# Two-layer encoder with MoE: small tensors loaded as rows and turned or spread on TensorE

### What does this kernel compute?

```python
for l in range(DEPTH):
    h = rmsnorm(x, norm_mix[l])
    proj = h @ w_in[l]
    da_q, da_k, da_v, c_q, c_kv, k_rope = jnp.split(proj, IN_SPLITS, axis=-1)
    da_q, da_k = apply_rope(da_q, cos_da, sin_da), apply_rope(da_k, cos_da, sin_da)
    lam = exp(sum(lq1[l] * lk1[l])) - exp(sum(lq2[l] * lk2[l])) + lambda_init
    o_da = diff_attention(da_q, da_k, da_v, lam)
    o_da = rmsnorm(o_da, da_subln[l], SUBLN_EPS) * (1.0 - lambda_init)
    q = rmsnorm(c_q, mla_q_norm[l]) @ mla_w_uq[l]
    kv = rmsnorm(c_kv, mla_kv_norm[l]) @ mla_w_ukv[l]
    ...
    o_ml = softmax_attention(q, k, v_ml, MLA_QK_DIM ** -0.5)
    x = x + jnp.concatenate([o_da, o_ml], axis=-1) @ w_out[l]
    h = rmsnorm(x, norm_ffn[l])
    x = x + (swiglu(h, ...) if l % 2 == 0 else moe_swiglu(h, ...))
return rmsnorm(x, norm_final)
```

### Which lines change?

The weights of the sub-norm and of the latents are no longer spread over 128 partitions by transfers. They are loaded as rows beside the norm weights, turned by the same transpose into columns of `gain_cols`, and applied per partition after the transposes of the latents and of the head outputs. The lambda vectors are loaded on one partition; the difference of the exponentials is spread by a product with a row of ones, which TensorE does after unit 7. Positions are loaded as two rows and turned on TensorE. Both halves of x are loaded first by the sync queue, and the five gain loads are issued by the ScalarE queue. The chain of positions, angles, sines, dots and exponential is placed ahead of the splits of units 4 and 5. The last stores are one per 128 tokens instead of two, and the order at the end changes. TensorE does six spare products before the first transpose.

```diff
+NORM_ROWS = 2 * DEPTH * KC
+Q_ROWS, KV_ROWS, SUB_ROWS = DEPTH * Q_RANK // P, DEPTH * KV_RANK // P, DEPTH
+GAIN_ROWS = NORM_ROWS + Q_ROWS + KV_ROWS + SUB_ROWS
...
-            def load_rows(l):
-                sp.dma_start(latent_gain[:, 0:Q_RANK], mla_q_norm[l:l + 1].to_broadcast([P, Q_RANK])).then_inc(small_loaded, 16)
-                sp.dma_start(latent_gain[:, Q_RANK:], mla_kv_norm[l:l + 1].to_broadcast([P, KV_RANK])).then_inc(small_loaded, 16)
-                sp.dma_start(sub_gain[:, :], da_subln[l:l + 1].to_broadcast([P, DA_V])).then_inc(small_loaded, 16)
-
             def load_start():
-                sp.dma_start(pos_i[:, :], positions.rearrange("o (t p) -> p (o t)", p=P),
-                             allow_slow_non_contiguous=True).then_inc(rope_in, 16)
+                sp.dma_start(pos_i[:, :], positions.rearrange("o (t p) -> (o t) p", p=P)).then_inc(rope_in, 16)
                 sp.dma_start(freq[:, :], freqs.to_broadcast([P, FREQS])).then_inc(rope_in, 16)
                 for i, vec in enumerate((lq1, lk1, lq2, lk2)):
-                    sp.dma_start(lam_vecs[:, i, :, :], vec.unsqueeze(0).to_broadcast([P, DEPTH, DA_DIM])).then_inc(lam_in, 16)
+                    sp.dma_start(lam_vecs[:, i, :, :], vec.unsqueeze(0)).then_inc(lam_in, 16)
...
                     if l == 0 and n == 0:
                         load_first()
+                        load_start()
                     else:
                         load(place, n, w_in_v[l, :, :, at:at + cols], cols)
-                    if l == 0 and n == 1:
-                        load_start()
-                        load_rows(0)
                     if l == 0 and n == 2:
                         load_small(0)
                     if l == 1 and n == 1:
                         sp.wait_ge(ml_proj, 3)
                         sp.wait_ge(lat_ready, 1)
                         load_small(1)
-                        load_rows(1)
...
-            sp.dma_start(x[:, 0, :], x_v[:, 0, :]).then_inc(x_loaded[0], 16)
-            for i, norm_w in enumerate((norm_mix, norm_ffn)):
-                sp.dma_start(gain_rows[i * DEPTH * KC:(i + 1) * DEPTH * KC, :],
-                             norm_w.rearrange("l (c p) -> (l c) p", p=P)).then_inc(gain_rows_loaded, 16)
+            for t in range(TOKS):
+                sp.dma_start(x[:, t, :], x_v[:, t, :]).then_inc(x_loaded[t], 16)
             attention(0)
...
-                for half, done in enumerate((left_done, right_done)):
-                    part = slice(half * 512, (half + 1) * 512)
-                    sp.wait_ge(done, t + 1)
-                    sp.dma_start(out_v[:, t, part], h[:, t, part]).then_inc(out_stored, 16)
-            sp.wait_ge(out_stored, 16 * 2 * TOKS)
+                sp.wait_ge(left_done, t + 1)
+                sp.wait_ge(right_done, t + 1)
+                sp.dma_start(out_v[:, t, :], h[:, t, :]).then_inc(out_stored, 16)
+            sp.wait_ge(out_stored, 16 * TOKS)
...
-                                  bank[g].rearrange("p (c t) -> p c t", c=4), ACT.Copy).then_inc(tT_hi, 1)
+                                  bank[g].rearrange("p (c t) -> p c t", c=4), ACT.Copy,
+                                  scale=sub_col(l) if half == 0 else 1.0).then_inc(tT_hi, 1)
...
-                sc.activation(cqT[:, :, :], bank[0].rearrange("p (c t) -> p c t", c=2), ACT.Copy).then_inc(cqT_ready, 1)
+                for c in range(2):
+                    at = NORM_ROWS + 2 * l + c
+                    ins = sc.activation(cqT[:, c, :], bank[0][:, c * S:(c + 1) * S], ACT.Copy, scale=gain_cols[:, at:at + 1])
+                ins.then_inc(cqT_ready, 1)
...
-            sc.dma_start(x[:, 1, :], x_v[:, 1, :]).then_inc(x_loaded[1], 16)
+            at = 0
+            for norm_w in (norm_mix, norm_ffn, mla_q_norm, mla_kv_norm, da_subln):
+                rows = norm_w.shape[0] * norm_w.shape[1] // P
+                sc.dma_start(gain_rows[at:at + rows, :],
+                             norm_w.rearrange("l (c p) -> (l c) p", p=P)).then_inc(gain_rows_loaded, 16)
+                at += rows
...
             norm(0)
-            high(Place(0, 0), [4, 5])
 
             sc.wait_ge(angles, 1)
             sc.activation(sines[:, 0, :, :], angle[:, :, :], ACT.Sin)
             sc.activation(sines[:, 1, :, :], angle[:, :, :], ACT.Sin, scale=0.5).then_inc(sines_ready, 1)
             sc.wait_ge(dots, 1)
             sc.activation(lam_exps[:, :, :], lam_dots[:, :, :], ACT.Exp).then_inc(lam_exp, 1)
+            high(Place(0, 0), [4, 5])
             attention(0)
...
+                for t in range(TOKS):
                     sc.wait_ge(row_r, t + 1)
...
+                    turned_o, hi = bank[g].rearrange("p (c t) -> p c t", c=4), oT_hi[half][at].bitcast(F32)
+                    if half == 0:
+                        ins = ve.scalar_tensor_tensor(out=oT_lo[half][at], in0=turned_o, scalar=sub_col(l), in1=hi,
+                                                      op0=ALU.mult, op1=ALU.subtract)
+                    else:
+                        ins = ve.tensor_tensor(oT_lo[half][at], turned_o, hi, ALU.subtract)
+                    ins.then_inc(tT_lo, 1)
...
-                ve.wait_ge(small_loaded, 80 * (l + 1))
-                ve.tensor_scalar(sub_scaled[:, :], sub_gain[:, :], 1.0 - lambda_init(l), None, ALU.mult)
                 ve.wait_ge(lat_sd_ready, l + 1)
                 chain(ve.reciprocal(lat_r[:, :, :], lat_sd[:, :, :]))
                 for t in range(TOKS):
                     for i, (a, n) in enumerate(((0, Q_RANK), (Q_RANK, KV_RANK))):
-                        ins = ve.scalar_tensor_tensor(out=latent[:, t, a:a + n], in0=rest[:, t, a:a + n],
-                                                      scalar=lat_r[:, t, i:i + 1], in1=latent_gain[:, a:a + n],
-                                                      op0=ALU.mult, op1=ALU.mult)
+                        ins = ve.tensor_scalar(latent[:, t, a:a + n], rest[:, t, a:a + n], lat_r[:, t, i:i + 1], None, ALU.mult)
                 ins.then_inc(lat_ready, 1)
                 low(place, range(8, 12))
                 rotate_da(l, 0, q_rot, (2, 3))
                 ve.wait_ge(lat_turned, 2 * l + 2)
-                ve.tensor_copy(ckT[:, :], bank[1][:, 0:S]).then_inc(ckT_ready, 1)
+                at = NORM_ROWS + Q_ROWS + l
+                ve.tensor_scalar(ckT[:, :], bank[1][:, 0:S], gain_cols[:, at:at + 1], None, ALU.mult).then_inc(ckT_ready, 1)
...
-                            for hd in range(DA_HEADS):
-                                o = h[:, t, hd * P:(hd + 1) * P]
-                                ins = ve.scalar_tensor_tensor(out=o, in0=o, scalar=o_r[:, t, hd:hd + 1], in1=sub_scaled[:, :],
-                                                              op0=ALU.mult, op1=ALU.mult)
-                            ins.then_inc(h_ready, 1)
+                            o = h[:, t, 0:DA_HEADS * P].rearrange("p (h c) -> p h c", c=P)
+                            ve.tensor_tensor(o, o, o_r[:, t, :].unsqueeze(2).to_broadcast([P, DA_HEADS, P]),
+                                             ALU.mult).then_inc(h_ready, 1)
...
-                ve.wait_ge(lam_exp, 1)
-                chain(ve.tensor_tensor(neg_lam[:, :], lam_exps[:, 1, :], lam_exps[:, 0, :], ALU.subtract))
+                ve.wait_ge(lam_spread, 1)
                 for l in range(DEPTH):
-                    ins = ve.tensor_scalar(neg_lam[:, l:l + 1], neg_lam[:, l:l + 1], -lambda_init(l), None, ALU.add)
-                chain(ins)
+                    ins = ve.tensor_scalar(neg_lam[:, l:l + 1], bank[7][:, 2 * P + l:2 * P + l + 1], -lambda_init(l), None, ALU.add)
+                ins.then_inc(lam_done, 1)
+                ve.wait_ge(lam_done, 1)
 
             ve.wait_ge(gains_turned, 1)
-            chain(ve.tensor_copy(gain_cols[:, :], bank[7][:, 0:2 * DEPTH * KC]))
+            n = NORM_ROWS + Q_ROWS + KV_ROWS
+            ve.tensor_copy(gain_cols[:, 0:n], bank[7][:, 0:n])
+            for l in range(DEPTH):
+                ins = ve.tensor_scalar(gain_cols[:, n + l:n + l + 1], bank[7][:, n + l:n + l + 1], 1.0 - lambda_init(l), None, ALU.mult)
+            chain(ins)
             ve.sem_inc(gains_ready, 1)
             turn_x(0, 0)
             low(Place(0, 0), [0], REST)
+            ve.wait_ge(rope_in, 32)
+            ve.tensor_copy(pos_row[:, :], pos_i[:, :]).then_inc(pos_ready, 1)
             turn_x(0, 1)
             low(Place(0, 0), range(1, 4), REST)
             norm(0)
-            low(Place(0, 0), [4, 5])
-
-            ve.wait_ge(rope_in, 32)
-            chain(ve.tensor_copy(pos_f[:, :], pos_i[:, :]))
+
+            ve.wait_ge(pos_turned, 1)
+            chain(ve.tensor_copy(pos_f[:, :], bank[7][:, P:P + TOKS]))
...
+            ve.wait_ge(lam_exp, 1)
+            ve.tensor_tensor(lam_diff[:, :], lam_exps[:, 1, :], lam_exps[:, 0, :], ALU.subtract).then_inc(lam_ready, 1)
+            low(Place(0, 0), [4, 5])
...
                 sum_row(0)
                 gain_left(0)
+                sum_row(1)
```

(64 more changed lines are left out.)

### Where does the old version spend its time?

One profiled execution on the slowest core, in us unless ns is written; L12 is line 12 of the kernel. 1 busy time (PEld: TensorE's weight loads), 2 busy tenths in 40 slices (PEclk: granted clock), 3 DMA queues, 4 the chain that ended last, 5 costly groups with the idle time before them and its releaser, 6 DMA issues.

```text
span 1439.7 us, 19740 instructions
## 1 busy us (share of the span) xinstructions
PE 1399.7 (97%) x6633; PEld 1163.9 (81%) x6633; DVE 1158.5 (80%) x1360; ACT 999.9 (69%) x1271; POOL 1.6 (0%) x13
## 2 busy tenths in 40 slices
PE   7999999999899999999999999999999999999997
PEld 6778888888688888888788888878888888888885
DVE  6784655467777988987998899789989979988996
ACT  6375444453757886887778688778878777777785
POOL 0000000000000000000000000000000000000000
PEclk9999999999999999999999999999999999999999
DMA  8415554374069997998899799889979989997970
GB/s 298 167 55 181 196 201 158 123 246 171 21 234 362 386 374 294 387 378 310 330 391 376 285 388 386 308 319 396 381 288 388 378 315 362 391 383 287 387 290 31
DMA packets 155382, 417.51 MB, mean 290 GB/s; under 512 B 5024, under 2 KB 10944, under 8 KB 147392
## 3 DMA queue, kind: packets, MB, share of 16 engines
q1 hardware_dynamic: 155184, 416.37, 77.4%
q10 hardware_dynamic: 144, 0.52, 0.1%
HBM read 415.84 MB, written 1.05 MB: 290 GB/s over the span
## 4 chain that ended last, share of the span: by engine, by line
PE 90%; DVE 4%; issue 2%; ACT 1%; SPq 1%; DMA 1%; DVEq 0%; ACTq 0%
PE psum L1376 27%; PE psum L1378 27%; PE psum L1377 27%; PE psum L1580 2%; PE psum L1658 2%; DVE w_lo L904 1%; DMA w_ukv<-in_mla_w_ukv 1%; PE psum L1542 1%; PE psum L1566 1%; PE psum L1634 1%; PE psum L1463 0%; SPq L421 0%; ACT arena L675 0%; DVE neg_max L1033 0%; PE psum L1734 0%
## 5 line engine op out<-in xcount | busy, mean ns | idle before, releaser
L904 DVE TENSOR_TENSOR w_lo<-raw,w_hi 128x1024 fp32r<-128x1024 f32 (+2 forms) x454 | 527.6, 1208 | 103.1 <-ACT w_hi L588 99.5
L588 ACT ACTIVATE w_hi<-raw 128x1024 fp32r<-128x1024 f32 (+2 forms) x454 | 462.3, 1048 | 128.4 <-PE psum L1378 123.3
L904 DVE TENSOR_TENSOR w_lo<-arena,w_hi 128x1024 fp32r<-128x1024 f32 x336 | 392.6, 1220 | 26.9 <-ACT w_hi L588 24.1
L588 ACT ACTIVATE w_hi<-arena 128x1024 fp32r<-128x1024 f32 x336 | 345.9, 1059 | 47.2 <-PE psum L1378 44.4
L1376 PE MATMUL psum<-w_hi,g_hi 128*128 128x512 f32 x928 | 367.6, 396 | 6.1 <-DVE w_lo L904 5.0
L1378 PE MATMUL psum<-w_hi,g_lo 128*128 128x512 f32 x928 | 362.2, 390 | 0.0
L1377 PE MATMUL psum<-w_lo,g_hi 128*128 128x512 f32 x928 | 361.4, 389 | 0.0
L1376 PE MATMUL psum<-w_hi,y_hi 128*128 128x512 f32 x568 | 222.0, 391 | 1.1 <-DVE y_lo L1104 1.1
L1378 PE MATMUL psum<-w_hi,y_lo 128*128 128x512 f32 x568 | 221.6, 390 | 0.0
L1377 PE MATMUL psum<-w_lo,y_hi 128*128 128x512 f32 x568 | 221.0, 389 | 0.0
L1376 PEld LDWEIGHTS psum<-w_hi,g_hi 128*128 128x128 f32 x928 | 175.3, 189 | 41.4 <-DVE w_lo L904 5.9
(11 more groups left out here) (205 smaller groups left out, 909.4 us busy)
## 6 DMA issues: line engine op xcount, KB each, us to landing
raw<-in_moe_w_gate SPq DMA_DIRECT2D x28, 2048.0 KB, 9.7
raw<-in_moe_w_up SPq DMA_DIRECT2D x28, 2048.0 KB, 9.8
arena<-in_moe_w_up SPq DMA_DIRECT2D x28, 2048.0 KB, 9.5
arena<-in_moe_w_down SPq DMA_DIRECT2D x28, 2048.0 KB, 9.1
arena<-in_moe_w_gate SPq DMA_DIRECT2D x28, 2048.0 KB, 9.5
raw<-in_moe_w_down SPq DMA_DIRECT2D x28, 2048.0 KB, 9.4
raw<-in_w_in SPq DMA_DIRECT2D x6, 2048.0 KB, 13.8
raw<-in_ffn_w_gate SPq DMA_DIRECT2D x5, 2048.0 KB, 7.8
```

The lines of the kernel that those rows point to most:

```text
L588: sc.activation(dst, src, ACT.Copy).then_inc(hi_ready, 1)
L904: ve.tensor_tensor(lo, src, hi, ALU.subtract).then_inc(lo_ready, 1)
```

### How long did it take before?

| what | value |
|---|---|
| median of 3 runs | 1437.46 us (1437.46 to 1438.53) |
| the profiled execution's own time | 1441.39 us |
| its span | 1439.7 us |
| TensorE busy | 1399.7 us (97%) |
| VectorE busy | 1158.5 us (80%) |
| ScalarE busy | 999.9 us (69%) |
| read from HBM | 415.84 MB, 290 GB/s over the span |
| mean granted TensorE clock | 0.993 |

### What was predicted before the run?

TensorE, fed by ScalarE `w_hi` and VectorE `w_lo`, was taken to bound the first 45 us. Costs 3 + 1.3 + 0.5 + 1.5 less gains 2.3 made about 4 us slower: 1441.5 us, range 1437.8 to 1445.5.

### Did it help?

The edit cost 0.57% of the run time.

The changed kernel took 1448.83 us in the median of 5 runs (1447.21 to 1449.97), the kernel before 1438.53 us beside it (1437.46 to 1441.86). The ratio is 1.0057, 95% interval 1.0042 to 1.0072: slower by about 8 us. A second measurement of the changed kernel gave 1.0042 (1.0023 to 1.0062).

What follows compares the result with a forecast made beforehand.

Steps and rivals of the forecast that it cites:

- a second idle of 3.4 us in place of the 2.1 us ahead of the latents: Before the latent transposes: `tables()` waits for the spread product issued after unit 7; counted as 1.3 us slower.
- A later start: At the first transposes: five gain transfers instead of two delay them by some 0.5 us.
- An idle of 3 us ahead of unit 4: First projection: splits of units 4 and 5 stand behind the positions-to-exponential chain; TensorE idles about 3 us.
- 1.5 us for a slow clock: After the idles in the first 45 us: a second idle may cost another 1 to 2 us; summed as 1.5.
- the 2.3 us of gains: Latents and ending: about 3 us saved if nothing else moved, counted as 2.3 us without the 1.03 us wait.
- 0.23 us for `sub_scaled`: Before the latent transposes: VectorE no longer spends 0.23 us on `sub_scaled`.
- 0.4 us for the scaling of the latents in each layer: Latent scaling on VectorE: plain `tensor_scalar` saves about 0.4 us in each layer.
- 0.7 us for the ending: End of the kernel: four stores become two and the second sum moves up, saving 0.7 us.
- The wait of 1.03 us for a transfer: Before the latent transposes: VectorE's 1.03 us wait for latent weights goes; already counted in the second idle.

### Why was the prediction right on the side and too small in the size?

The prediction was 1441.5 us, with a range up to 1445.5 us, 4 us above the kernel before; 1448.83 us were measured, 8 us (by the ratio) above it. Of the miss of 7.3 us some 4 lie in the price of the change and 3 in the base: the forecast started from 1437.46 us, the median of three runs, and in 31 and 14 other runs the same kernel had medians of 1440.9 and 1441.6 us.

**The main cause.** The changed kernel computes the difference of the lambda exponentials on one partition and lets TensorE spread it. That product of two columns was placed behind unit 7 of the first projection, and VectorE needs its result before it goes on to the key rotation and the latents, for which TensorE waits next. VectorE stood 8.16 us for it, and TensorE then 3.42 us. With that product alone moved forward, between units 5 and 6, the kernel went from a ratio of 1.0057 (1.0042 when measured again) to 0.9987 of the kernel before: the whole loss, 8 to 10 us. With that wait alone added to the kernel before, the kernel was 0.27% (3.9 us) slower. The prediction had this wait and its mechanism right; as a second idle of 3.4 us in place of the 2.1 us ahead of the latents it put it at 1.3 us.

**Why one product is worth more than its idle.** In the changed kernel units 4 to 7 run later, so VectorE had its tables at 30.4 us, with almost 8 us left until unit 7 ended at 38.1. Without the wait, even the 2.09 us of idle that the kernel before had in front of the latents is hidden; with the product moved, none was left and unit 8 started 4.0 us earlier (42.99 to 38.98). By the first scores the gain was 5.7 us (75.28 to 69.62): the granted clock from 44 to 48 us was 0.65 in the changed kernel, after the idle, and 1.00 with the product moved. The costs of the two orders do not simply add. Putting the splits of units 4 and 5 back won 3.3 to 5.5 us by the ratios while the product stood behind unit 7, and nothing that was measured once it was early (0.9987 without, 0.9982 with it).

**The costs that the prediction named.** It gave 6.3 us for four terms; at the start of unit 8 the profile shows 6.72 us (36.27 to 42.99), the terms below and 0.30 us for the product itself:

- A later start, forecast at 0.5 us: 0.58 us (first product at 11.70 before, 12.28 after).
- An idle of 3 us ahead of unit 4, because the splits of units 4 and 5 stand behind positions, sines and exponential: 1.87 us, and 2.60 us in a second profile of the changed kernel. It was less than forecast where units 0 to 3 themselves took longer. With the splits alone put back the ratio was 1.0019: a second cause, smaller than the first.
- 1.5 us for a slow clock: 1.89 us in units 0 to 3, which took 11.19 us instead of 9.30, and some 0.75 us net in units 4 to 7, after the 0.64 us of idle that went. Not all of the 1.89 us is clock: in the second profile units 0 to 3 took 10.00 us at full clock, 0.70 us more than before. And the rest comes and goes, as in that profile both stretches ran at full clock.
- A second idle of 3.4 us in place of 2.1 us: 3.42 us and 2.09 us.

**The step that failed.** In the sum of 6.3 us of costs less 2.3 us of gains, the costs came out, and it is the 2.3 us of gains that did not: the profile shows 0.5 us. The 2.3 us was also more than its parts, since 0.23 us for `sub_scaled`, 0.4 us for the scaling of the latents in each layer and 0.7 us for the ending give 1.7 us. The ending gained 0.11 us: the second sum moved up and the arithmetic took 6.00 us instead of 6.46, but the one store of 512 KB took back 0.35 us after it. The gains in the latents were counted for both layers. In layer 1 they are worth nothing, since TensorE waited for nothing there, in the kernel before, as this row of its timeline shows by having no idle in brackets:

```profile
334.59 0.60 PE L1479 MATMUL psum<-ident,arena 128*128 128x128 f32 x4
```

In layer 0 the missing `sub_scaled` and the shorter scaling lie behind the wait for the spread product and shorten only what that idle became. They were thus in the measured 3.42 us already, and taking them off again counted them twice: with the wait alone added to the kernel before, which still has `sub_scaled` and the longer scaling, the idle was 4.16 us. The wait of 1.03 us for a transfer, which the prediction rightly left to the second idle, was read as the price of loading the weights of the latents. Its row names `w_ukv`, which counts on the same semaphore and landed at 33.2 us, while the weights of the latents and of the sub-norm had all landed by 24.5. The one gain that the profile shows on the way is 0.4 us between the first scores and the output projection of layer 0 (6.69 us behind at the former, 6.31 us at the latter); no run shows what it comes from.

**What stays open.** Costs of 6.7 us less gains of 0.5 us account for the 6.0 us between the two profiled executions, but the ratio says 6 to 10 us. Both profiled executions of the changed kernel were among its fastest: 1447.42 us in a range of 1447.21 to 1449.97, and 1445.21 us, the lowest of five. The times of single stages vary too. The difference at the first scores of layer 1 is 7.9 us (365.83 and 373.71), at the last additions 6.0 us; in between lie stretches of slow clock that sit in other places in each execution. One such window of the kernel before, then one of the kernel after; the granted clock is the third number from the end, and in each of them the other kernel had 1.00:

```profile
700.00:720.00 20.00, 19.00 (x80) 15.81 (x81) 20.00 (x21) 14.29 (x16) 0.00 (x0) 0.91 0.91 331
```

```profile
140.00:160.00 20.00, 18.30 (x77) 14.73 (x76) 10.17 (x12) 8.38 (x12) 0.00 (x0) 0.91 0.41 149
```

How much of the last 1 or 2 us of the loss is owed to such stretches following from the later start, and how much is chance, was not settled. The same holds for the 8 to 10 us that moving the product won, of which the profiles show 5.7 us by the first scores.

### What carries over to other kernels?

A tiny result that crosses engines costs little by its size (0.30 us here) and much by its place in the queue: put the product in the producing engine's order as soon as its input is there, and ahead of long work, if another engine has work behind it that the first will wait for. When a change takes a cost off an engine, look whether anyone waited for that engine at that place and in each layer; a gain behind a new wait is already inside the length of that wait. Spreading small tensors on TensorE instead of by transfers is worth having here only once its waits are hidden: with the product early and the splits put back, the change as a whole won 0.18% (0.04 to 0.33%). And one semaphore for several transfers makes every reader wait for the last of them, as VectorE waited 1.03 us for `w_ukv` here.

### What did the runs show of the hardware?

The granted clock in the rows of the first 16 us is not to be trusted. With the splits of units 4 and 5 put back ahead of the chain, the window says 1.00 while each product of 416 columns takes 0.55 us, as under the 0.50 that the changed kernel shows for 13 to 16 us:

```profile
13.00:16.00 3.00, 2.98 (x9) 2.87 (x10) 3.00 (x6) 3.00 (x5) 0.00 (x0) 1.00 1.05 401
```

```profile
13.84 0.55 PE L1399 MATMUL psum<-w_hi,t_lo 128*128 128x416 f32 x1
14.19 0.55 PE L1397 MATMUL psum<-w_hi,t_hi 128*128 128x416 f32 x1
```

With the splits put back, the spread product early and the six spare products left out, such products took 0.55 us up to 18.8 us under a granted clock of 1.00. The duration of a known product is the better witness. The Trainium skill, in "TensorE: Matmul & The Clock Gate", section "Seeing it yourself", warns that the clock gate's trace events have been seen to be unreliable. This case agrees, with 1.00 beside 0.55 us.

After the idle of 3.42 us the window from 44 to 48 us of the changed kernel had a granted clock of 0.65, a mean of stretches at 1.2 and at 2.4 GHz. In the same page, section "What's actually happening", the Trainium skill calls the slow level the default that activity releases; the trace agrees as far as it goes, since these slow products come after idle and end under load. But the idle ahead of unit 4 was followed by slow products in one profile of the changed kernel (granted clock 0.79 from 24 to 32 us, after 1.87 us) and not in the other (1.00, after 2.60 us).

The issue of the transfers changed much. The four bytes of each position on its own partition and the spread frequencies took 2.43 and 3.02 us to issue before; with the positions as two rows, and both issued earlier, they took 0.69 and 0.36 us. The frequencies are the same transfer in both kernels, so most of the 3.02 us was not the cost of that transfer; what it stood behind was not tested. The row of the kernel before, then those of the kernel after:

```profile
6.22 3.02 SPq L432 DMA_DIRECT2D freq<-in_rope_freqs  x1
```

```profile
2.76 0.69 SPq L435 DMA_DIRECT2D pos_i<-in_positions  x1
...
3.48 0.36 SPq L436 DMA_DIRECT2D freq<-in_rope_freqs  x1
...
7.17 7.71 SPq L431 DMA_DIRECT2D w_uq<-in_mla_w_uq  x1
```

Not all of that time is gone from the queue: the issue of `w_uq` took 5.44 us before and 7.71 us after.
